# In-place softmax on two buffers, two more half-row buffers, and twelve early sums behind the out products

## The edit

The exponential is written in place: `prob` is `logit`. VectorE's writing of head n then waits for the transpose of head n - 2, and ScalarE's wait for that transpose goes. The two 1024-column buffers of `prob` are half-row buffers 12 and 13, which the out tiles may now take during the attention: nine of them instead of seven are gathered inside the attention steps, in a new order. Three early sums instead of eight stand ahead of the transposes of the merged rows, one behind these, and twelve behind the out products; the two unread products are gone. The second block of the query weights (q1, 2.1 MB) is asked for when the out products are done and no longer when the scores of head 0 are.

```diff
--- before.py
+++ after.py
@@ -76,22 +76,21 @@
 DOTS_AHEAD = 12
 DOTS_AT = (1, 2, 2, 3, 3, 3, 2, 0)
 WEIGHED = 24
-EARLY_Y_AT = (8, 16, 24, 32)
+EARLY_Y_AT = (3, 16, 24, 32)
 LAST_QUERIES_AT = 18
 GROUPS = OWN // EARLY - 1
 HEAD_TILES = GROUPS * PK // 4
 NTILES = PH * HEAD_TILES
 FIRST_BUFS = 6
 LAST_FIRST_BUFS = (5, 0, 1, 2, 3)
-SECOND_BUFS = (6, 7, 8, 9, 18, 19, 20, 10, 11, 12, 13, 14, 15, 16, 17, 4, 0, 1, 2, 6, 7, 8, 9, 10, 3, 11, 12, 13, 14, 15, 16, 17)
-EARLY_IN_STEP = ((32, 33, 34, 17), (35, 36, 18, 19), (37, 20, 21), (38, 22, 23, 24), (25, 26, 27), (28, 29, 30), (31,))
-EARLY_AFTER = tuple(range(39, 64))
+SECOND_BUFS = (19, 20, 6, 7, 8, 9, 12, 13, 18, 10, 11, 14, 15, 16, 17, 4, 0, 1, 2, 3, 6, 7, 8, 9, 12, 13, 10, 11, 14, 15, 16, 17)
+EARLY_IN_STEP = ((34, 35, 36, 17), (37, 38, 18, 19), (39, 40, 20, 21), (32, 22, 23, 24, 33), (25, 26, 27), (28, 29, 30), (31,))
+EARLY_AFTER = tuple(range(41, 64))
 EARLY_SIGNALS = tuple(f"row_in{b}" for b in range(16)) + ("g_rows_in", "ada_in0", "ada_in1", "ada_half_in0", "ada_half_in1")
 ROW_SIGNALS = ("row_in4", "ada_in1", "ada_half_in0") + tuple(f"row_in{b}" for b in (6, 7, 8, 9, 10, 0, 1, 2))
 EARLY_END = (56, 60, 64, 68)
 
 ADA_RING = 3
-IDLE_PRODUCTS = 2
 DVE_PIECES = 8
 ADA_PE = 2
 ADA_LAST = ((0, 4, "ada_rows0_in"), (4, 6, "ada_rows4_in"), (6, 8, "ada_rows6_in"))
@@ -212,7 +211,7 @@
 
     hr = lambda a, n: h_room[:, a:a + n]
     logit = [hr(u * D, D) for u in range(2)]
-    prob = [hr((2 + u) * D, D) for u in range(2)]
+    prob = logit
     probT = [hr((4 if u < 2 else 6) * D + u * D, D) for u in range(3)]
     soft, m = ([hr(6 * D + (2 * n + u) * HALF, HALF) for u in range(2)] for n in range(2))
     a = [q_room[:, u * HALF:(u + 1) * HALF] for u in range(2)]
@@ -449,8 +448,9 @@
             load("q0", I["w_query"][0])
             sp.wait_ge(sem("early_dot_done"), ETILES)
             sp.dma_start(x_own, I["x_own"]).then_inc(sem("x_own_in"), 16)
+            sp.wait_ge(sem("y_half_done"), 2)
+            load("q1", I["w_query"][1])
             sp.wait_ge(sem("s_done"), 2)
-            load("q1", I["w_query"][1])
             load("q3", I["w_query"][3])
             sp.wait_ge(sem("qp_done"), 3)
             load("q2", I["w_query"][2])
@@ -1014,6 +1014,7 @@
             for half in range(2):
                 pe.wait_ge(sem("merged_ready"), half + 1)
                 transpose4(6 + half, in_halves(t_sb)[half]).then_inc(sem("mergedT_done"), 1)
+            early_y(EARLY_Y_AT[0], EARLY_Y_AT[0] + 1)
             for n in range(2):
                 pe.wait_ge(sem("mergedT_ready"), n + 1)
                 slot_wait(pe, f"out{n}")
@@ -1029,11 +1030,7 @@
                 if n == 0:
                     last.then_inc(sem("out_first_done"), 1)
 
-            early_y(EARLY_Y_AT[0], EARLY_Y_AT[1])
-            for _ in range(IDLE_PRODUCTS):
-                pe.matmul(bank(7), ident, consts_sb[:, 0:HALF], start=True, stop=True)
-
-
+            early_y(EARLY_Y_AT[0] + 1, EARLY_Y_AT[1])
             for half in range(2):
                 pe.wait_ge(sem("h2_ready"), half + 1)
                 for k in range(4):
@@ -1374,8 +1371,6 @@
 
             def keep_prob(n):
                 act.wait_ge(sem("l_read"), n + 1)
-                if n >= 2:
-                    act.wait_ge(sem("turn_done"), n - 1)
                 act.activation(prob[n % 2], logit[n % 2], ACT.Exp, bias=neg_max[:, n:n + 1], scale=-1.0,
                                accum_out=sums[:, n:n + 1]).then_inc(sem("p_done"), 1)
 
@@ -1844,7 +1839,7 @@
             def smallest(n):
                 dve.wait_ge(sem("l_done"), n + 1)
                 if n >= 2:
-                    dve.wait_ge(sem("p_done"), n - 1)
+                    dve.wait_ge(sem("turn_done"), n - 1)
                 dve.tensor_tensor_reduce(logit[n % 2], two(4), work[:], -1.0, 3.0e38, ALU.add, ALU.min,
                                          neg_max[:, n:n + 1]).then_inc(sem("l_read"), 1)
 
@@ -2057,7 +2052,7 @@
                     pool.wait_ge(sem("ksb_done"), len(KSB_UNITS))
                 elif t == 4:
                     pool.wait_ge(*early_pe("s1"))
-                elif t == ETILES:
+                elif t == EARLY_IN_STEP[0][0]:
                     pool.wait_ge(sem("vsb_done"), NT)
                 elif early_buffer(t) == 18:
                     pool.wait_ge(*early_dve("chosen"))
```

## The program it belongs to

```python
h = rmsnorm(x, g_pre_mix) * (1 + scale1) + shift1
o_sb = stick_breaking_attention(q, k, v)            # 8 heads of 64
o_sa = dsa_attention(q, k, v, q_idx, k_idx, w_idx)  # 8 heads: softmax over the 256 picked keys
merged = sigmoid(gate_sb) * (o_sb @ w_up_sb) + sigmoid(gate_sa) * (o_sa @ w_up_sa)
x = x + gate1 * rmsnorm(merged @ w_out, g_post_mix)

h = rmsnorm(x, g_pre_ffn) * (1 + scale2) + shift2
q = h @ w_query                                     # 8 heads x 2 x 128
s = q . sub_keys                                    # top 16 of 128, twice, then top 16 of the pairs
a = h . expert_in[eid]                              # 128 experts for each token
y = sum(gate * gelu(a) * expert_out[eid])
x = x + gate2 * rmsnorm(y, g_post_ffn)
```

## The kernel as it stood

| | us |
|---|---|
| median of 3 runs | 775.12 (774.72 to 775.52) |
| the profiled execution's own time | 773.07 |
| its span, slowest core (core 2) | 771.3 |
| spans of the eight cores | 757.7 to 771.3 |
| PE busy in the span | 604.8 (78%) |
| DVE busy | 521.7 (68%) |
| POOL busy | 262.8 (34%) |
| ACT busy | 219.2 (28%) |

### One profiled run, no edit

The page is one execution under the profiler, slowest core; times in us unless marked ns, Lnnn a source line. Parts: engine busy times, 40 slices in busy tenths (PEclk is TensorE's granted clock), DMA queues, the critical chain, the costliest instruction groups (busy, mean ns, idle before and its releaser), DMA issues.

```text
span 771.3 us, 8043 instructions; the slowest of 8 cores (757.7 to 771.3 us)
## 1 busy us (share of the span) xinstructions
PE 604.8 (78%) x2774; PEld 292.6 (38%) x2774; DVE 521.7 (68%) x1191; ACT 219.2 (28%) x544; POOL 262.8 (34%) x240
## 2 busy tenths in 40 slices
PE   2899998998889899788989886758683837386564
PEld 2845663453434444465634644224310101011111
DVE  5716677899848777688632396775968676865444
ACT  1327534333241111356502222312122131310002
POOL 0100262614410035487461214422361616164410
PEclk9689999999999999999999887898988979699999
DMA  8999784895649689766799999999999999999993
GB/s 258 325 346 328 252 253 156 244 314 189 198 153 333 260 286 338 236 219 202 233 324 330 320 314 342 343 346 345 320 343 341 344 328 342 337 344 342 326 341 142
DMA packets 36651, 224.32 MB, mean 291 GB/s; under 512 B 4673, under 2 KB 5057, under 8 KB 19201
## 3 DMA queue, kind: packets, MB, share of 16 engines
q0 software_dynamic: 27072, 153.63, 59.6%
q1 hardware_dynamic: 9536, 70.16, 27.0%
q10 hardware_dynamic: 2, 0.02, 0.0%
HBM read 223.27 MB, written 0.52 MB: 290 GB/s over the span
## 4 chain that ended last, share of the span: by engine, by line
PE 37%; DMA 31%; DVE 15%; issue 6%; ACT 4%; another core or an unknown queue 3%; POOL 3%; SPq 1%; DVEq 0%; POOLq 0%; ACTq 0%
DMA ring<-in_experts,eid 9%; DMA h_room<-in_experts,eid 6%; DMA pair_room<-in_w_ada_rest 6%; PE ps L1115 6%; PE ps L570 5%; DMA kv_room<-in_experts,eid 5%; PE ps L560 5%; PE ps L532 4%; PE ps L594 3%; DMA ring<-in_w_ada_cols 3%; DVE ring L1827 2%; PE ps L1024 2%; POOL ada_row L2025 2%; DVE eid L1770 1%
## 5 line engine op out<-in xcount | busy, mean ns | idle before, releaser
L1115 PE MATMUL ps<-h_room 128*32 128x512 f32 x144 | 68.0, 665 | 57.2 <-DVE h_room L1973 57.2
L1115 PE MATMUL ps<-kv_room,h_room 128*32 128x512 f32 x108 | 54.9, 658 | 32.7 <-DVE h_room L1973 32.7
L2112 POOL DMA_INDIRECT h_room<-in_experts,eid x36 | 43.6, 1211 | 99.5 <-PE ps L1115 82.6
L2073 POOL DMA_INDIRECT ring<-in_experts,eid x36 | 40.3, 1119 | 83.9 <-DVE eid L1816 58.6
L1992 DVE CUSTOM_DVE_ANT_0 h_room<-h_room,ada_row 128x1024 f32<-128x1024 f32 x36 | 44.1, 1224 | 32.4 <-DMA h_room<-in_experts,eid 32.4
L1480 ACT ACTIVATE h_room<-h_room 128x1 f32<-128x1 f32 x96 | 18.6, 202 | 165.5 <-DVE h_room L1992 163.9
L1115 PE MATMUL ps<-ring,h_room 128*32 128x512 f32 x132 | 55.4, 609 | 11.9 <-DVE h_room L1973 11.9
L2025 POOL TENSOR_TENSOR ada_row<-ada_row,pair_room 128x512 f32<-128x512 f32 x32 | 42.9, 1340 | 62.0 <-ACT pair_room L1217 60.6
L560 PE MATMUL ps<-h_room,ring 128*128 128x512 f32 x128 | 59.4, 610 | 0.0
L570 PE MATMUL ps<-ring,h_room 128*128 128x512 f32 x128 | 56.5, 595 | 0.0
L2112 POOL DMA_INDIRECT kv_room<-in_experts,eid x27 | 32.3, 1197 | 65.0 <-PE ps L1115 49.2
(11 more groups left out here) (336 smaller groups left out, 1110.9 us busy)
## 6 DMA issues: line engine op xcount, KB each, us to landing
ada_room<-in_w_ada_rest POOLq DMA_DIRECT2D x8, 1024.0 KB, 7.4
pair_room<-in_w_ada_rest POOLq DMA_DIRECT2D x16, 512.0 KB, 6.3
ada_room<-in_w_query SPq DMA_DIRECT2D x4, 2048.0 KB
ring<-in_w_ada_cols SPq DMA_DIRECT2D x3, 2048.0 KB, 20.0
ring<-in_w_gate SPq DMA_DIRECT2D x3, 2048.0 KB, 22.4
ring<-in_w_query SPq DMA_DIRECT2D x3, 2048.0 KB
h_room<-in_xT SPq DMA_DIRECT2D x16, 256.0 KB, 16.3
ring<-in_w_up SPq DMA_DIRECT2D x2, 2048.0 KB
```

Of the source, the lines that this page charges most:

```text
L1115: last = pe.matmul(ps[tokens, half, :], diag[j % DIAGS], rows[j % ROWBUFS][:, D + half * HALF:D + (half + 1) * HALF], start=(j < GROUPS), ...
L2073: pool.indirect_dma_start(early_rows[early_buffer(t)], None, half_rows, bass.IndirectOffsetOnAxis(ap=eid[:, NPICK - 2 * ETILES + t:NPICK - ...
L2112: pool.indirect_dma_start(rows[j % ROWBUFS], None, I["experts"], bass.IndirectOffsetOnAxis(ap=eid[:, j:j + 1], axis=0)).then_inc(sem(row_s ...
```

## Measured

Change in run time: -0.34%.

| | before | after |
|---|---|---|
| median, 20 runs each | 774.16 us | 771.69 us |
| ratio, 95% interval | | 0.9966 (0.9949 to 0.9982), that is 2.6 us less (1.4 to 3.9) |
| the profiled execution's own time | 773.07 us | 772.50 us |
| its span, slowest core | 771.3 us (core 2) | 770.7 us (core 3) |
| mean span of its eight cores | 766.3 us | 763.8 us |

The account below looks back on a forecast made before the run. The prediction took the DMA engines to set the end from about 385 us on. Terms 3.1 + 1.1 = 4.2 us, rounded up to 4.5 off 775.1, gave 770.6 us, range 766.5 to 775.0.

Parts of the forecast that it names:

- The DMA engines set the end from about 385 us on: From 500 to 750 us DMA engines are busy 0.99 at 338 GB/s; earlier changes count only by moving bytes or closing gaps.
- Two tiles are 3.1 us, the main term: Attention steps: two freed buffers let two more out tiles be requested there, 2 x 0.52 MB leaving the full stretch, 3.1 us.
- The new wait for the transpose of head n - 2 costs nothing: Attention steps: VectorE's new wait is free, because TensorE makes that transpose before the scores VectorE needs next anyway.
- The moved sums bring the picks 4 to 5 us earlier: Between up products and merged-row transposes: 6.2 us for eight sums becomes 1 to 2, so head 0's picks come 4 to 5 earlier.
- That closes the gap at 435 us, 1.1 us, and a little more for smaller gaps: 435 to 440 us, DMA share 0.78: earlier picks and query weights fill 1.1 us idle; total 4.2 rounded up to 4.5.
- The strongest way to the other side: Delayed sums and early query weights make the sixteenth sum hold h2 transposes and first gather some 6 us: 778 us; slower: 0.10.

## Afterwards

### Why the direction was right and the size too large

**The main cause.** Two more tiles of 0.52 MB each are gathered while the attention runs, and so leave the stretch in which the DMA engines are full and set the end. The experiments compare mean spans of cores within one series of executions. With the in-place softmax and the two buffers alone, everything else as before, the mean span fell by 3.0 us (1.4 to 5.0), and in a second series by 3.5 (0.7 to 5.7). With everything but the buffers it fell by 0.3 (1.8 less to 1.2 more). With two tiles taken out of the attention instead, it rose by 3.5 (1.7 to 5.9). The bytes go the same way. From 300 to 380 us a core moved 17.2 MB with five tiles inside the attention (two cores), 18.5 with the seven of the kernel before, 19.1 with seven and all the rest of the change (six cores), and 19.6 to 20.1 with nine. In the time of the slowest core these series resolve only the five tiles (1.5% more, 0.7 to 2.4); for the buffers alone the ratios to the kernel before are 0.990 (0.977 to 1.003) and 0.996 (0.988 to 1.004).

**"The DMA engines set the end from about 385 us on": right.** On the slowest cores the full stretch, 500 to 750 us, ran at share 0.99 and 338 GB/s before and after. By the Trainium skill (DMA: Bandwidth & Descriptors, section Bandwidth), the memory side holds a core to about 358 GB/s for transfers from HBM when both cores of a pair are streaming; the 338 that the rows show over this stretch lie a little under it.

**"Two tiles are 3.1 us, the main term": right.** Measured alone 3.0 and 3.5 us, with 1.13 MB more moved by 380 us where the tiles make 1.05.

**"The new wait for the transpose of head n - 2 costs nothing": right as far as the runs go.** The buffers alone bring that wait with them and still gain the full 3 us. In the changed kernel's profile the eight minimum reductions that carry the wait start at 315.6 to 367.3 us, against 315.7 to 367.5 before.

**"The moved sums bring the picks 4 to 5 us earlier": this step failed.** The out products do start 4.7 us sooner, mean of the cores (398.5, now 393.8), but that number is in part luck. The forecast took 6.2 us for the eight sums from the slowest core; on the eight cores they took 3.6 to 6.2 us, 4.7 in the mean, and what is left of them takes 1.4 us. That is 3.3 us. The other 1.4 us come from a delay that the forecast did not have: on cores 0 to 3 of the kernel before, the out products started 3.8 to 5.2 us behind the start of the transposes, because ScalarE's copy of the transposed rows came late, where the other four cores took 1.3 us and all eight of the changed kernel 1.6. The first whole-row gather, which waits for the picks, is only 2.6 us sooner (434.9, now 432.3). With the sums and the weights left as they were and the two buffers alone changed, the out products started at 396.9 us and that gather at 431.2, so these profiles show nothing at the picks that the moved sums brought. Behind the out products their 3 us are lost again. On core 3 after the change VectorE waits until 415.2 us for the core's own rows of x, which are asked for only when the last early dot is done, though the out products had ended at 413.5 us. ScalarE's copy of the transposed h2 then starts at 428.8 us, where the transposes ended at 423.0.

**"That closes the gap at 435 us, 1.1 us, and a little more for smaller gaps": this step failed too, and it is where the forecast was too large.** The gap was closed: from 430 to 440 us the DMA share went from 0.92 to 1.00. But it had stood on four of the eight cores only, and with the buffers alone it is closed as well (share 1.00 in both series), so the earlier sums and weights are not what was needed to close it. And closing it won nothing: from 450 to 470 us the share fell from 0.96 to 0.93 and from 470 to 500 us from 0.98 to 0.965, and over 430 to 520 us it is 0.973 before and 0.971 after. The idle time had only moved. Before the fourth whole-row gather GpSimd waits for all 32 early sums, and that gather is issued at 458.2 us in both kernels, mean of the cores: earlier picks release three gathers, no more, and the transfers brought forward are missing later. These are shares of one execution each. Over the profiles of all the kernels tried they lie between 0.95 and 0.985 from 430 to 520 us (cores under 783 us), and they do not follow the times: the lowest belongs to the buffers alone. A gap counted as closed must be followed to the next thing that refills the queue.

**What sets the time of the last early tile is argued, not shown.** From its issue to the sum that uses it, it takes 36.3 us in the changed kernel and 33.2 before, mean of the eight cores. Before the change it was 21 to 31 us on cores 0 to 3, where the second query weights were asked for latest (432 to 439 us), and 39 to 45 us on cores 4 to 7, where they were asked for at 416 to 425 us. By the Trainium skill (DMA: Bandwidth & Descriptors, section Queues, rings and completion order), each engine takes turns between the queues that have work, so weights asked for early do take turns from tiles already queued; the cores of the kernel before agree with that. So does the changed kernel with its second weights asked for late again: 30.6 us, mean of six cores. The buffers alone do not fit so simply: with the weights asked for at 419 to 436 us the tile took 37.8 us. In the time, the change with the weights late was 2.5 us faster than before (0.8 to 4.1), where the whole change had 2.6 in another series: no difference that these runs can resolve.

**The strongest way to the other side did not happen.** It had the sixteenth sum hold the h2 transposes and the first gather by some 6 us, for 778 us. TensorE did stand idle between the last of the twelve, 0.4 to 0.9 us at a time on core 3, between 417.9 and 420.3 us, but h2 itself was ready only at 421.4 us, and the transposes started at 421.87. On five of the other cores TensorE waited 1.0 to 4.1 us for h2, with the sums done.

**The size.** 3.1 + 1.1 + 0.3 us were forecast. The first term measured 3.0 to 3.5, the others nothing that the runs resolve, and the whole 2.6 (1.4 to 3.9). In the profiles a lead of 1.13 MB at 380 us (3.3 us at 338 GB/s) has become 0.77 MB (2.3 us) at 520 us: the idle share did not fall, and the engines moved 328 instead of 332 GB/s from 430 to 520 us. Whether the moved sums and the early weights cost a part of a microsecond stays open: beside the buffers alone, in one series, the whole change was 1.0 us slower, with an interval from 3.5 us slower to 2.3 us faster.

### What to carry to other kernels

Where the DMA engines are full to the end, count bytes: here, what was moved into an earlier stretch with room in it came back at about the rate of the full stretch (3.1 us by that rate, 3.0 and 3.5 measured), and taking tiles out measured it in the other direction. A shorter path in front of such a stretch is worth only the idle time that it removes in total, and here one gate farther on (the last early sum before the fourth gather) kept that total where it was. So after a gap is closed, sum the DMA share up to the start of the full stretch, not at the gap. And look at all cores before a row of the slowest one becomes a term of the sum: here both the 6.2 us of sums and the gap at 435 us were larger on it than in the mean.

### What the runs showed of the hardware that was not expected

ScalarE's copy of the transposed h2 started late on cores 0 to 3 of the profiles before and after the change and not on the others, with a release that the profile cannot name. In the profiles of the experiments a late copy with no release named is seen only on some of cores 4 to 7. After the change, core 3 and core 4, timeline of ScalarE:

```profile
419.68 0.20 ACT L1140 ACTIVATE small_sb<-small_sb 128x1 f32<-128x1 f32 x1
428.82 0.59 ACT L1424 COPY causal<-ps 128x512 f32<-128x512 f32 x1 [8.93 <-remote]
```

```profile
408.99 0.20 ACT L1140 ACTIVATE small_sb<-small_sb 128x1 f32<-128x1 f32 x1
410.79 1.25 ACT L1424 COPY causal<-ps 128x512 f32<-128x512 f32 x2 [1.60 <-PE ps L1037]
```

On core 3 the transposes it waits for had ended at 423.0 us, 5.9 us earlier; on core 4 the copy starts while the second half of them runs. The copy of the transposed merged rows, ahead of the out products, was late in the same way on cores 0 to 3 of the kernel before alone. Its core 3, with the transposes that this copy waits for at 398.00 us:

```profile
398.00 1.09 PE L473 MATMUL ps<-consts_sb,kv_room 128*128 128x128 f32 x8
402.52 1.07 ACT L1408 COPY kv_room<-ps 128x512 f32<-128x512 f32 x2 [23.99 <-remote]
403.16 1.22 PE L1024 MATMUL ps<-kv_room 128*128 128x512 f32 x1 [4.07 <-ACT kv_room L1408]
```

At the time of the late copy of h2 the DMA engines were full on core 3 and core 4 alike (share 0.96 from 423 to 429 us on core 3, 1.01 from 408 to 412 us on core 4). The cause of the late copies was not tried. Since the kernel before lost 2.5 to 3.9 us by one of them on the cores that had the gap at 435 us, a part of that gap may belong to it; that is argued, not shown.
